# Attention layer on eight cores: weighted values with heads innermost, branch ends read from the accumulator banks, and three GpSimd jobs given to VectorE

### What does this kernel compute?

```python
# fox: log-decay sums c, a softmax over all earlier keys
s = einsum('bhqd,bkhd->bhqk', qi, k) * SCALE + ci[..., None] - c[:, :, None, :]
o = einsum('bhqk,bkhd->bqhd', masked_softmax(s, kpos <= qpos), v)
# sparse attention, three branches with a relative bias and gates
o_cmp = einsum(softmax(q . kc + bias), vc);   imp = einsum(p_cmp, overlap)
sel = top_k(imp, 16)                          # blocks of 64 keys
o_slc = softmax(q . k_sel + bias) . v_sel;    o_win = softmax(q . k_win + bias_win) . v_win
o = sum(sigmoid(gate) * (o_cmp, o_slc, o_win))
```

### Which lines change?

- The values `VF` and the weighted values `VPs` are laid out with heads innermost, `[65, 8]` in place of `[8, 65]`. ScalarE writes `VF` and TensorE reads a head of `VPs` with 16 bytes from element to element; the weights are broadcast over the outer dimension.
- `vp`, the window's `pm` and the bf16 copy of `c_sum` are done by VectorE, whole. GpSimd keeps the two sums of branch results, the casting DMAs and the later stages.
- `fin` reads the accumulator banks; the two copies to `EV` are gone. The next branch's first product waits for the end of `fin`.
- A unit's product comes 5 units after its scores (before: 6), but for the first units of a branch, 8, 8, 7, 7, 6 and 6 (before: 8, 8, 7, 7 and then 6). `fin` and `sum` come one unit later behind the last product, and the ranking steps 2 to 2.5 places later.

```diff
-RANKING = ((22.5, "c_imp"), (25.5, "c_top", 0), (27, "c_top", 1), (31.5, "c_pn"), (33, "c_pno"))
-CHAIN_UNITS = 35
-LAG = 6
-FIRST_LAGS = (8, 8, 7, 7)
+RANKING = ((25, "c_imp"), (28, "c_top", 0), (29.5, "c_top", 1), (33.5, "c_pn"), (35, "c_pno"))
+CHAIN_UNITS = 37
+LAG = 5
+FIRST_LAGS = (8, 8, 7, 7, 6, 6)
...
-                later(lag, ("fin", g, ph))
+                later(lag + 1, ("fin", g, ph))
                 if ph != "fox":
-                    later(lag + 3, ("sum", g, ph))
+                    later(lag + 4, ("sum", g, ph))
...
-    VF = A0.get([32, 8, 65], BF16)
+    VF = A0.get([32, 65, 8], BF16)
...
-    VPs = [AE.get([8, 65], BF16) for _ in range(8)]
-    EV = AE.get([8, 65], F32)
+    VPs = [AE.get([65, 8], BF16) for _ in range(8)]
...
 (pool)
-            elif kind == "vp" and s[2] % 2 == 1:
...
-                e.tensor_tensor(VPs[j % 8], VF[:, j, :, :], wv, ALU.mult).then_inc(*e_vpP.up((g, j)))
-            elif kind == "pm":
...
-                    e.tensor_tensor(P3[:, 0:4, :], P3[:, 0:4, :], EBW[:, j - 2 * g + 4, 0:4, :], ALU.mult).then_inc(*e_pmP.up(u))
-            elif kind == "c_sum":
...
-                e.tensor_copy(ebf[:, :, 0:ncol], sb[:, :, 0:ncol]).then_inc(*k_bf.up((g, grp)))
...
 (act)
-                e.activation(VF[:, j, :, 0:64], bank(4 * (j % 2))[:, 0:512].rearrange("p (h d) -> p h d", h=8), AF.Copy)
+                e.activation(VF[:, j, 0:64, :].rearrange("p d h -> p h d"), bank(4 * (j % 2))[:, 0:512].rearrange("p (h d) -> p h d", h=8), AF.Copy)
...
 (pe, pv)
-                    if ti == 0 and h % 4 == 0 and (g, ph) != (SEQ[0], "fox"):
-                        e.wait_ge(*e_ev.at((*branch_before(g, ph), h // 4)))
-                    V = VPs[j % 8][:, h, :] if ph == "fox" else (VW if ph == "win" else VS)[:, j, h // 4, :]
+                    if ti == 0 and h == 0 and (g, ph) != (SEQ[0], "fox"):
+                        e.wait_ge(*e_fin.at(branch_before(g, ph)))
+                    V = VPs[j % 8][:, :, h] if ph == "fox" else (VW if ph == "win" else VS)[:, j, h // 4, :]
...
 (dve)
-            elif kind == "vp" and s[2] % 2 == 0:
+            elif kind == "vp":
...
-                wv = wgb[:, j, :].rearrange("p (h o) -> p h o", o=1).broadcast_to([128, 8, 65])
+                wv = wgb[:, j, :].rearrange("p (o h) -> p o h", o=1).broadcast_to([128, 65, 8])
...
-                    v.tensor_tensor(P3[:, 4:8, :], P3[:, 4:8, :], EBW[:, j - 2 * g + 4, 4:8, :], ALU.mult)
+                    v.tensor_tensor(P3, P3, EBW[:, j - 2 * g + 4, :, :], ALU.mult)
...
             elif kind == "fin":
+                acc = pairs[2].rearrange("p (b c) -> p b c", b=2)[:, :, 0:260].rearrange("p b (h d) -> p b h d", h=4)
...
-                for n in range(2):
-                    v.tensor_copy(EV[:, n * 4:n * 4 + 4, :], bank(4 + n)[:, 0:260].rearrange("p (h d) -> p h d", h=4)).then_inc(*e_ev.up((g, ph, n)))
-                v.wait_ge(*e_ev.at((g, ph, 1)))
-                v.tensor_scalar(rl, EV[:, :, 64], 1e-30, None, ALU.max)
+                v.tensor_scalar(rl.rearrange("p (b h) -> p b h", b=2), acc[:, :, :, 64], 1e-30, None, ALU.max)
...
-                    v.tensor_tensor(ofb[buf(g)], EV[:, :, 0:64], rl.rearrange("p (h o) -> p h o", o=1).broadcast_to([128, 8, 64]), ALU.mult)
+                    v.tensor_tensor(ofb[buf(g)].rearrange("p (b h) d -> p b h d", b=2), acc[:, :, :, 0:64],
+                                    rl.rearrange("p (b h o) -> p b h o", b=2, o=1).broadcast_to([128, 2, 4, 64]), ALU.mult)
...
             elif kind == "c_sum":
...
+                if (g, grp) != (SEQ[0], 0):
+                    v.wait_ge(*k_tr.at((g, 0) if grp else (earlier(g), 1)))
+                v.tensor_copy(ebf[:, :, 0:ncol], sb[:, :, 0:ncol]).then_inc(*k_bf.up((g, grp)))
```

More of the change, by code:

```diff
@@ L540, in _program @@
     t_tbl, t_bao = sig("t_tbl"), sig("t_bao")
-    e_go, e_wg, e_vpD, e_pmD, e_ev, e_fin = sig("e_go"), sig("e_wg"), sig("e_vpD"), sig("e_pmD"), sig("e_ev"), sig("e_fin")
+    e_go, e_wg, e_vp, e_pm, e_fin, k_bf = sig("e_go"), sig("e_wg"), sig("e_vp"), sig("e_pm"), sig("e_fin"), sig("k_bf")
     k_acc, k_top, k_eT, k_on, k_pno, o_out = sig("k_acc"), sig("k_top"), sig("k_eT"), sig("k_on"), sig("k_pno"), sig("o_out")
     f_t, g_x1, g_hT, g_at, h_x1, h_o = sig("f_t"), sig("g_x1"), sig("g_hT"), sig("g_at"), sig("h_x1"), sig("h_o")
-    e_vpP, e_pmP, k_bf, e_onw, o_nb, f_mt, g_xn = (sig("e_vpP"), sig("e_pmP"), sig("k_bf"), sig("e_onw"), sig("o_nb"), sig("f_mt"),
-                                                   sig("g_xn"))
+    e_onw, o_nb, f_mt, g_xn = sig("e_onw"), sig("o_nb"), sig("f_mt"), sig("g_xn")
     def fm_out(stl, n):
@@ L553, in vp_done @@
     def vp_done(g, j):
-        return (e_vpD if j % 2 == 0 else e_vpP).at((g, j))
+        return e_vp.at((g, j))
     def scores(u):
@@ L636, in sp @@
         e.wait_ge(*e_qk.at((15, "fox", 31)))
-        e.wait_ge(*e_vpD.at((15, 30)))
-        e.wait_ge(*e_vpP.at((15, 31)))
+        e.wait_ge(*e_vp.at((15, 31)))
         for i in range(4):
@@ L848, in act @@
                 e.wait_ge(*a_vf.at(j))
-                e.activation(VF[:, j, :, 0:64], bank(4 * (j % 2))[:, 0:512].rearrange("p (h d) -> p h d", h=8), AF.Copy).then_inc(*a_vfo.up(j))
+                e.activation(VF[:, j, 0:64, :].rearrange("p d h -> p h d"), bank(4 * (j % 2))[:, 0:512].rearrange("p (h d) -> p h d", h=8), AF.Copy).then_inc(*a_vfo.up(j))
             if stl == 7:
@@ L899, in act @@
                 if g != SEQ[0]:
-                    e.wait_ge(*e_vpD.at((earlier(g), 2 * earlier(g))))
-                    e.wait_ge(*e_vpP.at((earlier(g), 2 * earlier(g) + 1)))
+                    e.wait_ge(*e_vp.at((earlier(g), 2 * earlier(g) + 1)))
                 e.activation(wgb[:, 0:nj, :], wgt[:, 0:nj, :], AF.Exp).then_inc(*e_wx.up(g))
@@ L1160, in pe @@
                 Pt = Pts[place[u] % 9]
-                if ph == "win":
-                    e.wait_ge(*e_pmP.at(u))
                 if ph == "win" or ph == "slc" and j >= 2 * g - 1:
-                    e.wait_ge(*e_pmD.at(u))
+                    e.wait_ge(*e_pm.at(u))
                 else:
@@ L1346, in dve @@
         v.tensor_tensor(tbld[0:32, :], tblf[0:32, :], t31r[0:32, :], ALU.subtract).then_inc(*t_tbl.up())
-        v.memset(VF[:, :, :, 64:65], 1.0)
+        v.memset(VF[:, :, 64:65, :], 1.0)
         v.memset(VS[:, :, :, 64:65], 1.0)
@@ L1461, in dve @@
                     v.wait_ge(*e_pv.at((earlier(g), "fox", 2 * earlier(g) + 1)))
-                wv = wgb[:, j, :].rearrange("p (h o) -> p h o", o=1).broadcast_to([128, 8, 65])
-                v.tensor_tensor(VPs[j % 8], VF[:, j, :, :], wv, ALU.mult).then_inc(*e_vpD.up((g, j)))
+                wv = wgb[:, j, :].rearrange("p (o h) -> p o h", o=1).broadcast_to([128, 65, 8])
+                v.tensor_tensor(VPs[j % 8], VF[:, j, :, :], wv, ALU.mult).then_inc(*e_vp.up((g, j)))
             elif kind == "pm":
@@ L1471, in dve @@
                         v.wait_ge(*ld_eb.at(("w", 5)))
-                    v.tensor_tensor(P3[:, 4:8, :], P3[:, 4:8, :], EBW[:, j - 2 * g + 4, 4:8, :], ALU.mult).then_inc(*e_pmD.up(u))
+                    v.tensor_tensor(P3, P3, EBW[:, j - 2 * g + 4, :, :], ALU.mult).then_inc(*e_pm.up(u))
                 else:
                     v.wait_ge(*e_ex.at(u))
-                    v.tensor_tensor(P3, P3, EBS[:, j - 2 * g + 1, :, :], ALU.mult).then_inc(*e_pmD.up(u))
+                    v.tensor_tensor(P3, P3, EBS[:, j - 2 * g + 1, :, :], ALU.mult).then_inc(*e_pm.up(u))
             elif kind == "fin":
                 ph = s[2]
+                acc = pairs[2].rearrange("p (b c) -> p b c", b=2)[:, :, 0:260].rearrange("p b (h d) -> p b h d", h=4)
                 v.wait_ge(*e_pv.at((g, ph, 2 * g + 1)))
@@ L1480, in dve @@
                     v.wait_ge(*e_fin.at(branch_before(g, ph)))
-                for n in range(2):
-                    v.tensor_copy(EV[:, n * 4:n * 4 + 4, :], bank(4 + n)[:, 0:260].rearrange("p (h d) -> p h d", h=4)).then_inc(*e_ev.up((g, ph, n)))
-                v.wait_ge(*e_ev.at((g, ph, 1)))
-                v.tensor_scalar(rl, EV[:, :, 64], 1e-30, None, ALU.max).then_inc(*v_step.up(("r", g, ph)))
+                v.tensor_scalar(rl.rearrange("p (b h) -> p b h", b=2), acc[:, :, :, 64], 1e-30, None, ALU.max).then_inc(*v_step.up(("r", g, ph)))
                 v.wait_ge(*v_step.at(("r", g, ph)))
@@ L1490, in dve @@
                         v.wait_ge(*o_tr.at(earlier(g, 2)))
-                    v.tensor_tensor(ofb[buf(g)], EV[:, :, 0:64], rl.rearrange("p (h o) -> p h o", o=1).broadcast_to([128, 8, 64]), ALU.mult).then_inc(*e_fin.up((g, ph)))
+                    v.tensor_tensor(ofb[buf(g)].rearrange("p (b h) d -> p b h d", b=2), acc[:, :, :, 0:64],
+                                    rl.rearrange("p (b h o) -> p b h o", b=2, o=1).broadcast_to([128, 2, 4, 64]), ALU.mult).then_inc(*e_fin.up((g, ph)))
                 else:
@@ L1496, in dve @@
                         v.wait_ge(*o_nb.at(earlier(g)))
```

(4 more changed lines are left out.)

### What does the profiler show before the change?

One profiled execution on the slowest core, in us unless ns is written; L12 is line 12 of the kernel. 1 busy time (PEld: TensorE's weight loads), 2 busy tenths in 40 slices (PEclk: granted clock), 3 DMA queues, 4 the chain that ended last, 5 costly groups with the idle time before them and its releaser, 6 DMA issues.

```text
span 1924.5 us, 41127 instructions; the slowest of 8 cores (1899.2 to 1924.5 us)
## 1 busy us (share of the span) xinstructions
PE 1636.9 (85%) x14652; PEld 922.0 (48%) x14652; DVE 892.7 (46%) x1582; ACT 977.0 (51%) x1542; POOL 464.3 (24%) x456
## 2 busy tenths in 40 slices
PE   6799998677777787878677878899999999999897
PEld 3456655544444554555445544344444444344343
DVE  1335444365766767585657574233242151340422
ACT  3345452376876786979687878233232041230321
POOL 3100003144443443463534352122200000000000
PEclk9899999787878887989797979899999999999898
DMA  9933328623232211303031314711047357254343
GB/s 178 185 110 95 99 88 114 108 41 41 48 46 47 47 29 30 73 20 72 20 56 31 73 42 132 214 56 33 1 150 223 98 151 232 104 165 169 110 153 110
DMA packets 149032, 182.65 MB, mean 95 GB/s; under 512 B 59545, under 2 KB 115617, under 8 KB 147395
## 3 DMA queue, kind: packets, MB, share of 16 engines
q1 hardware_dynamic: 129940, 130.46, 22.5%
q0 software_dynamic: 18896, 49.56, 15.5%
HBM read 195.40 MB, written 50.89 MB: 128 GB/s over the span
## 4 chain that ended last, share of the span: by engine, by line
PE 65%; ACT 12%; issue 9%; DVE 9%; DMA 3%; SPq 1%; DVEq 0%; ACTq 0%; POOL 0%; POOLq 0%
PE pair L997 63%; ACT arena L909 10%; ACT arena L922 2%; DVE arena L1463 1%; DMA arena<-xf 1%; DMA out<-arena 1%; DVE arena L1518 1%; PE pair L1006 1%; DVE arena L1482 1%; DMA arena<-ohc 1%; DVE arena L1515 1%; DVE arena L1472 1%; SPq L670 1%; DVE arena L1552 0%; DVE arena L1475 0%
## 5 line engine op out<-in xcount | busy, mean ns | idle before, releaser
L997 PE MATMUL pair<-arena 128*128 128x65 bf16 (+10 forms) x13936 | 1600.2, 278 | 240.6 <-ACT arena L909 78.8
L997 PEld LDWEIGHTS pair<-arena 128*128 128x128 bf16 (+2 forms) x13936 | 874.4, 103 | 937.9 <-issue 411.8
L909 ACT ACTIVATE arena<-pair 128x1024 bf16<-128x1024 f32 x634 | 619.4, 1032 | 184.5 <-PE pair L997 178.5
L943 ACT ACTIVATE arena<-pair 128x512 f32<-128x512 f32 x128 | 76.0, 597 | 312.0 <-PE pair L997 308.4
L786 POOL TENSOR_TENSOR arena<-arena 128x520 bf16<-128x520 bf16 x136 | 160.8, 1196 | 52.1 <-PE pair L997 51.5
L1630 DVE SCALAR_TENSOR_TENSOR arena<-pair,arena 128x512 bf16<-128x512 f32 x128 | 88.0, 690 | 119.4 <-ACT arena L943 119.4
L1463 DVE TENSOR_TENSOR arena<-arena 128x520 bf16<-128x520 bf16 x136 | 125.3, 933 | 9.3 <-PE pair L997 7.5
L795 POOL TENSOR_TENSOR arena<-arena 128x512 bf16<-128x512 bf16 x90 | 112.8, 1283 | 66.1 <-ACT arena L909 66.1
L1600 DVE TENSOR_TENSOR arena<-pair,arena 128x512 f32<-128x512 f32 x32 | 20.6, 686 | 199.8 <-PE pair L997 199.8
L816 POOL TENSOR_SCALAR arena<-arena 128x1024 bf16<-128x1024 f32 x16 | 17.9, 1118 | 299.8 <-ACT arena L962 299.8
L1472 DVE TENSOR_TENSOR arena<-arena 128x512 bf16<-128x512 bf16 x90 | 72.0, 837 | 14.8 <-ACT arena L909 14.0
(11 more groups left out here) (141 smaller groups left out, 953.0 us busy)
## 6 DMA issues: line engine op xcount, KB each, us to landing
arena<-wf_bf SPq DMA_DIRECT2D x256, 128.0 KB, 2.9
arena<-wf_bf SPq DMA_DIRECT2D x128, 256.0 KB, 3.9
arena<-xf SPq DMA_DIRECT2D x32, 512.0 KB, 4.9
wf_bf<-wf POOLq DMA_DIRECT2D x32, 512.0 KB, 8.6
arena<-xo SPq DMA_DIRECT2D x16, 512.0 KB, 4.8
out<-arena SPq DMA_DIRECT2D x16, 512.0 KB, 2.8
h_own<-arena POOLq DMA_DIRECT2D x8, 512.0 KB, 6.0
q_own<-arena POOLq DMA_DIRECT2D x8, 512.0 KB, 3.1
```

The lines of the kernel that those rows point to most:

```text
L909: e.activation(Pts[n % 9], scores(u)[:, :], AF.Exp, scale=SCALE).then_inc(*e_ex.up(u))
L943: e.activation(sqr[n % 2], bank(2 + ffc % 4)[:, 0:512], AF.Square).then_inc(*g_sq.up(n))
L997: return e.matmul(o, lhsT, rhs, start=first, stop=last, skip_group_check=True)
```

### How long did it take before?

| | before |
|---|---|
| time, median of 3 runs | 1922.61 us (1919.2 to 1924.14) |
| the profiled execution's own time | 1926.02 us |
| its span, slowest core (5) | 1924.5 us |
| spans of the eight cores | 1899.2 to 1924.5 us |
| PE busy | 1636.9 us (85%) |
| ScalarE (ACT) busy | 977.0 us (51%) |
| VectorE (DVE) busy | 892.7 us (46%) |
| GpSimd (POOL) busy | 464.3 us (24%) |

### What did the forecast say?

ScalarE's exponentials were taken to set the attention's pace, with only their waits for TensorE, and TensorE's for VectorE, able to pay. About 20 plus some 15 less about 5 gave 30 us off 1922.6: 1892 us, range 1862 to 1932.

### Faster or slower?

Run time went up by 5.0%.

| | before | after |
|---|---|---|
| time, median | 1923.38 us (1919.2 to 1924.38) | 2020.34 us (2017.43 to 2047.91) |
| ratio of times, 95% interval | | 1.0504 (1.0485 to 1.0522) |
| profiled execution: spans of the eight cores | 1899.2 to 1924.5 us | 2002.6 to 2018.6 us |
| mean granted clock of the cores | 0.913 to 0.925 | 0.839 to 0.848 |

The kernel is slower by 97 us, 5.0%.

The account below looks back on a forecast made before the run.

Parts of the forecast that it names:

- TensorE waits for VectorE: Attention, 430 to 1200 us: TensorE stands at VectorE 29.2 us for transposed-tile evictions and 11.8 us for accumulator copies.
- VectorE's queue gets shorter: Attention: VectorE does all 272 weighted values in some 110 us, no more than half cost before; L1552's eviction comes earlier.
- half of 41 us of waits: Attention: half of TensorE's direct waits for VectorE would go, a gain of about 20 us.
- 15 us more: Attention: weighted values and window multiplications no longer come late from GpSimd, a gain of some 15 us.
- 5 for branch ends: Branch ends: banks are freed about half a microsecond later, after the whole chain, a loss of about 5 us.
- VectorE's 520 elements take about 0.4 us: Weighted values: with unit stride in both operands, an operation should take about 0.4 us instead of 946 ns on average.
- the strongest way to slower: Fox units: TensorE's read of values 16 bytes apart could bring 1950 us; slower as a whole had chance 0.21.
- a fox unit's 16 matmuls take 0.75 us: Fox units in attention: TensorE's matmuls take 0.75 us before the change, against ScalarE's exponential of 1.03.
- doubled products would stay hidden: Fox units: if the eight value products merely doubled in time, the unit would stay under the exponential.
- tripled ones would make the unit 1.25 us: Fox units: tripled products add half a microsecond; 272 units would cost 60 us more, 1950 us after the gain.

### Why was the prediction wrong?

The prediction was 1892 us, faster by 30; the kernel takes 2020.3, slower by 97. Main cause: TensorE reads the weighted values of the fox branch, its streamed operand (the one that passes through the loaded weights column by column), with 16 bytes from column to column, and each of those products takes about 117 ns where it took 32 at the full clock. With the old layout alone put back the changed kernel takes 1843.9 us, so the layout costs about 176 us, and all else in the change gains 81 (from 1925.4 on the same chip). The layout alone, put into the kernel before, costs 122 us.

- That TensorE waits for VectorE, and that VectorE's queue gets shorter: right, and too small. VectorE's busy time fell from 892.7 to 771.7 us. The forecast took half of 41 us of waits and 15 us more, less 5 for branch ends; without the layout the change gained 81. In that run TensorE's wait for the eviction of transposed tiles fell from 42.8 to 3.8 us over the attention, the waits at branch ends rose from 11.8 to 19.2, and ScalarE's idle time behind TensorE went from 178.5 to 103.6 us over the run. Which of the banks read at branch ends, the jobs taken from GpSimd and the lags gave how much of it was not tried apart.
- That with heads innermost VectorE's 520 elements take about 0.4 us: right, 0.45 us. What it is worth by itself is not shown. With the heads outside VectorE took 0.735 us, and the time was 1843.9 us; with four heads innermost and 0.46 us it was 1844.2 and 1845.7, but there TensorE's products were slower at the full clock, 59 ns against 32, so a gain and a loss may have cancelled.
- That the strongest way to slower is TensorE's read with 16 bytes between columns: the right mechanism, with a price of 1950 us, and slower as a whole had a chance of 0.21. The step that failed is the price of this read, which the forecast's sum put at nothing. It was argued that a fox unit's 16 matmuls take 0.75 us against an exponential's 1.03, that doubled products would stay hidden, and that tripled ones would make the unit 1.25 us.
  - The products became 3.7 times as long at the full clock, 117 ns against 32. From eight such products to the next it was 1.37 us there, already more than the exponential's 1.03. Even without a change of the clock the read would not have been hidden.
  - The clock did not stay either. The 0.75 us was read at the granted clock 1.00; at 0.50 a unit without gaps takes 1.10 us and one with gaps of 16 bytes 1.58. With either layout the clock falls in places where TensorE has issued little, as at the start of a fox branch (busy 0.97 of 2 us in one such window); with the gaps it also fell at 853 us, behind two windows (848 to 852 us) in which TensorE was busy 3.59 of 4 us. Without gaps it came back within some 7 us in the branch shown; with them it was at 0.50 (1.2 GHz) for 536 of 920 us of the attention, against 126 of 752. Twice the products without gaps did not hold it down (136 of 816 us), nor did gaps of 8 bytes (mean clock 0.941 to 0.953). So it goes with the gaps of 16 bytes, not with the amount of work.
  - TensorE's time is not hidden even without any of this: with the products issued twice, without gaps, the kernel took 61 us more, 28 ns for each product, and ScalarE's idle time behind TensorE rose from 103.6 to 163.5 us. The exponential is the longest step of a steady unit at the full clock; that TensorE falls behind at branch ends and at the `c_` steps (the compressed branch's, strewn between the units) is a reading, not tried apart.
- The sum of the loss, an estimate from these rows: 272 fox units, each 1.58 instead of 1.03 us, give 150 us, of the 176 measured. At 1.37 us, the full clock, they would give 92; so the read itself makes up the larger part, and the lower clock adds to it.
- Not the cause: ScalarE's write of the values with the same gaps. It went from 0.60 to 2.46 us each (medians of 32), but all of these writes lie ahead of the attention, which began only 4.4 us later than before, and with TensorE's read alone freed of gaps the kernel took 1910.5 and 1912.7 us, though ScalarE still wrote with them and VectorE now paid 1.11 us for its read.

Why the clock stays low with gaps of 16 bytes is open. The Trainium skill (TensorE: Matmul & The Clock Gate, "Part 1: The HAM clock gate") says that the gate goes by how busy TensorE has been. By the profile's count it was busy nearly all along (59.26 of 60 us at a granted clock of 0.52), so if that rule holds here, the chip does not count as busy what the profile does; no run shows what it counts.

### What carries over to other kernels?

A layout has several readers: what makes one engine's operation half as long may be read with gaps by TensorE, so look at the distance between the elements of a matmul's streamed operand first. Where an inner dimension is wanted for VectorE, take as few elements as it needs: with 4 bf16 values instead of 8 VectorE was as fast, and the loss was gone, though nothing was gained over the old layout. And read a TensorE time together with the granted clock of its stretch: slack that was seen at 1.00 (0.75 us against 1.03) may be none at 0.50 (1.10), and the layout of an operand can go with the level at which the stretch runs (536 of 920 us at 0.50 here, against 126 of 752).

### What did the runs show of the hardware?

- A product of 65 bf16 columns, start to start among its like: 32 ns at the granted clock 1.00 and 54 at 0.50 with 2 bytes from column to column, 59 and 60 with 8, about 117 at both with 16. Only without gaps did the clock matter much.
- A fox unit of 8 score and 8 value products, at the granted clock 0.50: 1.10 us with 2 bytes from column to column of the values, 1.14 with 8, 1.58 with 16.
- ScalarE's write of 128x512 bf16 from the accumulators: 0.60 us without gaps, 1.33 with 8 bytes from element to element, 2.46 with 16.
- VectorE's product of 128x520 bf16 with a broadcast: 0.46 us in unit steps, 0.735 with the weight held along the inner dimension, 1.11 with a read 16 bytes from element to element, 2.61 with a write 130 bytes from element to element.
- The Trainium skill (SBUF — State Buffer, the note on "cachelines" behind the port formula) says that two accesses in one line of 16 bytes are wanted for the full rate, and each step to a new line costs. For TensorE's read the runs agree in part. At the granted clock 0.50 8 bytes, two accesses to a line, cost 0.04 us a unit and 16 bytes 0.48; at 1.00 8 bytes are not at the full rate, 59 ns a product against 32. For ScalarE's write they don't agree: it pays at 8 bytes already. The same note counts a distance of 8 bf16 values as free; here that distance is the 16 bytes that cost most.
